# A decoder layer with 32 experts: expert weights in transfers of 1 MB in place of 2 MB

## What was changed

Gate/up's second half is moved in four transfers of 128 rows and down's weights in four of 256 rows, 1 MB each, in place of two of 2 MB. Gate/up's first half stays at two of 2 MB. Each transfer has its own semaphore of arrival, TensorE waits for each on its own, and SyncE waits for each part of the buffer on its own. The semaphores that TensorE raised once for each 2 MB part are replaced by two counters: `gu_used`, raised after each of the eight 128-row blocks of gate/up, and `dn_used`, raised after every second block of down. VectorE and ScalarE wait on the same counters for the end of gate/up and of down.

```diff
--- before.py
+++ after.py
@@ -317,16 +317,18 @@
 
             def weights(e, g, u):
 
-                at = parts[3 if g == 0 and e[1] else g] + 4096 * u
-                dst = sb[:, at:at + 4096]
+                size = 2048 if g else 4096
+                at = parts[3 if g == 0 and e[1] else g] + size * u
+                dst = sb[:, at:at + size]
                 if g < 2:
-                    rows = 512 * g + 256 * u
-                    src = w_gate_up[0, bass.ds(e[0], 1), rows:rows + 256]
+                    n = 128 if g else 256
+                    rows = 512 * g + n * u
+                    src = w_gate_up[0, bass.ds(e[0], 1), rows:rows + n]
                     arrived = f"gu_odd{u}" if g == 0 and e[1] else f"gu_in{2 * g + u}"
                 else:
-                    src = w_down[0, bass.ds(e[0], 1), 512 * u:512 * u + 512]
+                    src = w_down[0, bass.ds(e[0], 1), 256 * u:256 * u + 256]
                     arrived = f"dn_in{u}"
-                k = 2 if g < 2 else 4
+                k = (2, 1, 2)[g]
                 sp.dma_start(dst.rearrange("p (k n) -> p k n", k=k), src.rearrange("a (k p) n -> p k (a n)", p=128)).then_inc(S(arrived), 16)
 
             def bias_row(e):
@@ -346,28 +348,34 @@
             sp.wait_ge(S("attn_rows"), 2)
             sp.wait_ge(S("out"), 16 * 14)
             for g in range(3):
-                for u in range(2):
+                for u in range(4 if g else 2):
                     weights((0, 0), g, u)
             sp.wait_ge(S("moe_zero"), 2)
             bias_row((0, 0))
 
-            used = ["gu_used0", "gu_used1", "gu_used2", "gu_done", "dn_used0", "dn_done"]
-
-            def first_item(e):
-                return sp.value_load(tab[0:1, bass.ds(e + TAB_ST, 1)], min_val=0, max_val=ITEMS - 1)
+            def gu_free(begin, k):
+
+                sp.wait_ge(S("gu_used"), begin * KD + (k + 1))
+
+            def dn_free(begin, u):
+
+                sp.wait_ge(S("dn_used"), begin * 4 + (u + 1))
+
+            def first_item(e, least=0):
+                return sp.value_load(tab[0:1, bass.ds(e + TAB_ST, 1)], min_val=least, max_val=ITEMS - 1)
 
             def part0(e):
 
-                begin = first_item(e[0] - 1)
+                begin = first_item(e[0] - 1, 1)
                 for u in range(2):
-                    sp.wait_ge(S(used[u]), begin)
+                    gu_free(begin, 2 * u + 1)
                     weights(e, 0, u)
 
             def expert(e, other, ahead):
 
 
 
-                begin, before_ = first_item(e[0]), first_item(e[0] - 1)
+                begin, before_ = first_item(e[0], 1), first_item(e[0] - 1)
                 if ahead:
                     before2 = first_item(e[0] - 2)
                     with sp.If(before_ < before2 + 2):
@@ -377,10 +385,12 @@
                         part0(other)
                 sp.wait_ge(S("bias_used"), begin)
                 bias_row(e)
-                for g in (1, 2):
-                    for u in range(2):
-                        sp.wait_ge(S(used[2 * g + u]), begin)
-                        weights(e, g, u)
+                for u in range(4):
+                    gu_free(begin, 4 + u)
+                    weights(e, 1, u)
+                for u in range(4):
+                    dn_free(begin, u)
+                    weights(e, 2, u)
             sp.wait_ge(S("table"), 1)
             sp.wait_ge(S("ybias"), 6)
             weights((1, 1), 0, 0)
@@ -950,15 +960,12 @@
                             pe.wait_ge(S(f"gu_in{k // 2}"), 8 * e + 16)
                         elif k % 2 == 0 and part == 3:
                             pe.wait_ge(S(f"gu_odd{k // 2}"), 8 * e + 8)
-                        elif k % 2 == 0:
-                            pe.wait_ge(S(f"gu_in{k // 2}"), 16 * e + 16)
+                        elif part == 1:
+                            pe.wait_ge(S(f"gu_in{k - 2}"), 16 * e + 16)
                         for q in range(4):
                             at = parts[part] + 2048 * (k % 4) + 512 * q
                             last = mm(outs_[q], xg[:, k, 64 * t:64 * t + m], sb[:, at:at + 512], False, k == KD - 1)
-                        if k == KD - 1:
-                            last.then_inc(S("gu_done"), 1)
-                        elif k % 2 == 1:
-                            last.then_inc(S(f"gu_used{k // 2}"), 1)
+                        last.then_inc(S("gu_used"), 1)
                     with pe.If(odd < 1):
                         for k in range(4):
                             rows(k, 0)
@@ -998,8 +1005,8 @@
                     for k in range(KD):
                         if k in (0, 2):
                             pe.wait_ge(S("h_ev"), 2 * n + 1 + k // 2)
-                        if k % 4 == 0:
-                            pe.wait_ge(S(f"dn_in{k // 4}"), 16 * e + 16)
+                        if k % 2 == 0:
+                            pe.wait_ge(S(f"dn_in{k // 2}"), 16 * e + 16)
                         at = 128 * (k % 4) + 64 * (k // 4)
                         for hf in range(2):
 
@@ -1011,9 +1018,8 @@
                             else:
                                 last = mm(PS[2 + hf][p:p + 64, :], hT[:, at:at + 64], dn_w[:, k, 512 * hf:512 * hf + 512],
                                           k == 0, k == KD - 1)
-                        if k == 3:
-                            last.then_inc(S("dn_used0"), 1)
-                    last.then_inc(S("dn_done"), 1)
+                        if k % 2 == 1:
+                            last.then_inc(S("dn_used"), 1)
                 with pe.If(few < 1):
                     rows(False)
                 with pe.If(few > 0):
@@ -1023,6 +1029,8 @@
             pe.wait_ge(S("moe_zero"), 2)
             pe.wait_ge(S("odd_in"), 16)
             pe.wait_ge(S("table"), 1)
+            pe.nop().then_inc(S("gu_used"), KD)
+            pe.nop().then_inc(S("dn_used"), 4)
             gather(1)
             y_bias(2)
             y_bias(3)
@@ -1283,7 +1291,7 @@
                     copy(hT[:, 256 * hf:256 * hf + 256], PS[4][:, 256 * hf:256 * hf + 256]).then_inc(S("h_ev"), 1)
 
             def y_rows(i, t):
-                act.wait_ge(S("dn_done"), 2 * i + t + 1)
+                act.wait_ge(S("dn_used"), 4 * (2 * i + t) + 8)
                 if t == 0:
                     act.wait_ge(S("combined"), 6 * i + 6)
                 copy(ysb[64 * t:64 * t + 64, 0, :], PS[2][64 * t:64 * t + 64, :])
@@ -1807,7 +1815,7 @@
                 dve.engine_nop().then_inc(S("xg"), 1)
 
             def swiglu(i, t):
-                dve.wait_ge(S("gu_done"), 2 * i + t + 1)
+                dve.wait_ge(S("gu_used"), KD * (2 * i + t) + 2 * KD)
                 ts(gsb_, PS[0][:, :], LIMIT, None, ALU.min).then_inc(S("g_min"), 1)
                 few = is_few(i, t)
                 with dve.If(few < 1):
```

## The computation

```python
logits = xt @ w_router + b_router                 # 320 x 32
top_logit, top_expert = lax.top_k(logits, 4)
gates = softmax(top_logit)
# for each expert e, x = the tokens that chose it:
gu = x @ w_gate_up[e] + b_gate_up[e]              # w_gate_up[e]: 1024 x 2048
gate = minimum(gu[:, :1024], 7.0)
up = clip(gu[:, 1024:], -7.0, 7.0)
h = (up + 1.0) * gate * sigmoid(1.702 * gate)
y = h @ w_down[e] + b_down[e]                     # w_down[e]: 1024 x 1024
# each token: h + sum over its 4 experts of gate * y
```

## Baseline

| what | before |
|---|---|
| median time | 1517.18 us |
| profiled execution, its span | 1517.81 us, 1515.9 us |
| TensorE matmuls busy | 1313.0 us (87%) |
| VectorE busy | 505.0 us (33%) |
| ScalarE busy | 241.0 us (16%) |
| bytes moved by DMA, mean rate | 431.79 MB, 285 GB/s |
| rate in most slices from 568 to 1400 us | 416 to 422 GB/s |
| transfers of gate/up weights, issue to landing | 128 of 2048 KB, 22.4 us |
| transfers of down weights, issue to landing | 64 of 2048 KB, 18.9 us |
| TensorE idle ahead of a bias matmul, for a bias transfer | 86.1 us |

### Its profile

How to read it: one execution, slowest core, us unless ns; L and a number is a source line. 1 busy time by engine, 2 the same in 40 slices (tenths; PEclk the granted TensorE clock), 3 DMA queues, 4 the chain that set the end, 5 groups by cost and what they waited for, 6 DMA issues and landing times.

```text
span 1515.9 us, 20835 instructions
## 1 busy us (share of the span) xinstructions
PE 1313.0 (87%) x6981; PEld 620.1 (41%) x6982; DVE 505.0 (33%) x1104; ACT 241.0 (16%) x545; POOL 63.6 (4%) x74
## 2 busy tenths in 40 slices
PE   4996899997797889677997999577979999999997
PEld 2664565564535334122433343132433443343443
DVE  1246667565515313211223113111321312211323
ACT  1122333332501011000111001000110111010111
POOL 2003110100301000000000000000000000000000
PEclk8998999999898999878999999778999999999999
DMA  8104021110170599999989999999997999999845
GB/s 290 36 26 163 9 55 31 43 51 15 39 298 1 222 387 420 421 420 418 419 328 419 420 417 420 419 421 416 422 421 292 422 399 420 420 420 418 353 180 203
DMA packets 98203, 431.79 MB, mean 285 GB/s; under 512 B 19098, under 2 KB 27605, under 8 KB 65396
## 3 DMA queue, kind: packets, MB, share of 16 engines
q1 hardware_dynamic: 96862, 429.61, 70.3%
q0 software_dynamic: 688, 1.20, 0.3%
q10 hardware_dynamic: 622, 0.59, 0.1%
HBM read 429.51 MB, written 2.23 MB: 285 GB/s over the span
## 4 chain that ended last, share of the span: by engine, by line
PE 65%; DMA 15%; SPq 8%; DVE 4%; issue 3%; ACT 2%; DVEq 2%; ACTq 1%
PE bank L513 61%; DMA arena<-in_b_gate_up_dram 10%; SPq L330 5%; DMA arena<-in_w_gate_up_dram 4%; PE bank L516 4%; SPq L334 1%; SPq L357 1%; DVE arena L1310 1%; ACT arena L1072 1%; DMA arena<-in_w_in_dram 1%; DVE m L1310 1%; DMA arena<-in_conv_w_dram 1%; DVE arena L1313 0%; DVE m L1517 0%; DVEq L1582 0%
## 5 line engine op out<-in xcount | busy, mean ns | idle before, releaser
L513 PE MATMUL bank<-arena 128*32 128x512 f32 (+9 forms) x5768 | 1157.9, 534 | 45.9 <-ACT arena L1072 23.6
L513 PEld LDWEIGHTS bank<-arena 128*64 128x64 f32 (+3 forms) x5768 | 513.0, 153 | 662.7 <-issue 573.8
L1313 DVE TENSOR_SCALAR arena<-bank 128x512 f32<-128x512 f32 (+2 forms) x92 | 62.8, 682 | 709.6 <-PE bank L513 700.4
L1072 ACT ACTIVATE arena<-bank 128x256 f32<-128x256 f32 (+3 forms) x264 | 121.6, 487 | 431.0 <-PE bank L516 228.8
L513 PE MATMUL bank<-arena,cst 1*32 1x512 f32 (+5 forms) x308 | 55.0, 746 | 95.1 <-DMA arena<-in_b_gate_up_dram 86.1
L516 PE MATMUL bank<-cst,arena 128*128 128x128 f32 (+5 forms) x663 | 102.5, 285 | 39.1 <-DMA arena<-in_conv_w_dram 11.8
L1278 ACT ACTIVATE arena<-arena 128x512 f32<-128x512 f32 x36 | 22.7, 630 | 571.5 <-DVE arena L1313 571.5
L516 PEld LDWEIGHTS bank<-cst,arena 128*128 128x128 f32 (+5 forms) x663 | 78.3, 146 | 77.0 <-issue 45.4
L1310 DVE TENSOR_TENSOR arena<-arena,bank 128x512 f32<-128x512 f32 (+1 forms) x135 | 83.8, 679 | 19.4 <-PE bank L513 18.9
L1554 DVE TENSOR_REDUCE s<-arena 128x8 f32<-128x512 f32 x64 | 43.9, 686 | 77.5 <-ACT arena L1203 75.3
L513 PEld LDWEIGHTS bank<-arena,cst 1*32 1x32 f32 (+3 forms) x308 | 10.5, 139 | 127.9 <-issue 124.4
(11 more groups left out here) (175 smaller groups left out, 277.1 us busy)
## 6 DMA issues: line engine op xcount, KB each, us to landing
arena<-in_w_gate_up_dram SPq DMA_DIRECT2D x128, 2048.0 KB, 22.4
arena<-in_w_down_dram SPq DMA_DIRECT2D x64, 2048.0 KB, 18.9
arena<-in_cache_kv_latent_dram SPq DMA_DIRECT2D x64, 128.0 KB, 2.0
arena<-in_w_in_dram SPq DMA_DIRECT2D x2, 2048.0 KB, 19.7
arena<-in_w_out_dram SPq DMA_DIRECT2D x1, 4096.0 KB, 12.8
arena<-in_w_in_dram SPq DMA_DIRECT2D x2, 1344.0 KB, 11.5
arena<-in_w_uq_dram SPq DMA_DIRECT2D x1, 1152.0 KB, 6.9
arena<-in_x_prompt_dram SPq DMA_DIRECT2D x1, 1024.0 KB, 7.2
```

Source lines behind the costliest of these rows:

```text
L513: return pe.matmul(out, lhsT, rhs, start=a, stop=b)
L1072: return act.activation(out, in_, ACT.Copy)
L1313: return dve.tensor_scalar(out, a, s1, s2, op0, op1) if s2 is not None else dve.tensor_scalar(out, a, s1, None, op0)
```

## Expected

The weight stream bounds the expert stage from about 535 to 1137 us, so only places where it runs dry can gain: 1.8 + 1.2 = 3.0 us, from 1517.2 to 1514.2 us, range 1510.5 to 1519.0 us.

## Measured

About level: a run takes 0.15% less time than it did.

The changed kernel takes 1515.33 us (median of 20 runs, 1513.62 to 1517.66), beside 1517.20 us for the kernel before (median of 20 runs beside it). The ratio is 0.9985 with a 95% interval of 0.9978 to 0.9992: a gain of 2.3 us by the ratio, between 1.2 and 3.3.

A forecast was written before the change was run, and what follows sets the result against it.

The forecast's parts named there:

- While the stream is full, finer transfers gain nothing.: Expert stage, about 535 to 1137 us: the same bytes move at the same rate, and waits only move to the next bias row.
- Gate/up's quarters are worth nothing.: Implied for gate/up's second half in 1 MB transfers: the sum counted gains only where down's transfers were awaited.
- The first place: At 531 us, first down transfer issued: with quarters it can go 1.8 us earlier, a gain lasting to the end.
- The longer gaps near 768 and 1168 us: They end when gate/up's first half is freed, which stays at 2 MB, so they give nothing.
- The second place: At 1214 us: 1.2 us of lost transfer is regained, counting because the stream sets the waits at 1267 and 1358 us.
- a fixed cost for each added transfer: On a full queue, a supposed 0.05 us for each of some 100 transfers ahead of 1358 us: 5 us, giving 1519.2 us.

## Afterwards

### Why the prediction was right, and where one of its sizes was off

**The main cause.** The change gains 2.3 us (1.2 to 3.3) because down's first quarter of weights is free 1.7 us sooner than its first half was, at the two places where the weight stream had run dry and was waiting for exactly that buffer. The first of those transfers started 3.69 us after the first down matmul before, and 1.98 us after it in the changed kernel; the stretch from that matmul to the fifth item's bias matmul, which the stream delivers, shrank from 87.81 to 86.06 us. With down's quarters alone it was 85.89 us and the time 0.11% under the kernel before (0.01 to 0.21). With the same 1 MB transfers and the same waits of TensorE, but each pair started only when its 2 MB were free, it was 87.43 us and the time that of the kernel before (ratio 0.9996, 0.9987 to 1.0005). This interval overlaps that of the changed kernel (0.9978 to 0.9992), so it is the stretch and not the time that decides. Of this stretch, the part from the first freed down transfer on took 83.74 to 84.29 us in all six kernels; what differs is when that transfer can start.

**"While the stream is full, finer transfers gain nothing."** Right. Between the 13th and the 23rd item, where TensorE waits about 8 us for a bias row that is queued behind weights in many of the items, ten experts' weights took 303.28 us before and 303.26 us after. TensorE's waits for bias rows add up to 86.1 and 86.5 us: its largest wait, which the change does not touch. That the stream is full "from about 535 us to 1137 us" was read too broadly: two of the profile's slices there have 387 GB/s (531 to 568 us) and 328 GB/s (758 to 796 us), and the prediction itself counts a gap near 768 us. The sum did not use this.

**"Gate/up's quarters are worth nothing."** The prediction implied it, by counting only down. Right: with gate/up's quarters alone the first stretch took 87.68 us and the ratio to the kernel before was 1.0000 (0.9990 to 1.0010).

**"The first place gives 1.8 us."** Right: 1.75 us.

**"The longer gaps near 768 and 1168 us give nothing."** No gain from sooner freeing shows there, but the stretches around them did not stay equal. From the 5th to the 13th item the profile before took 218.89 us and that of the changed kernel 217.91; with each pair started only when its 2 MB were free it was 217.76, so the stretch is shorter without sooner freeing too. At the 8th item, just after TensorE had idled 7.86, 8.24 and 7.41 us for a bias row, the gate/up product took 16.85, 16.25 and 15.50 us in these three profiles, with a mean granted clock of 0.61, 0.67 and 0.75 in the 10 us from its bias matmul. Why the clock came back at different times is open; each is one execution.

**"The second place gives 1.2 us."** This is the term that was mis-sized. The idle part of the stream near 1214 us did vanish (291 GB/s before, 409 after), but the stretch from the 25th to the 28th item's bias matmul shrank by 0.82 us, from 78.63 to 77.81. This size is the less certain one: with gate/up's quarters alone, where no gain was expected, the same stretch took 79.93 us in its one profile. The 0.82 us did go through to the next bias row that the stream sets: from item 28 to item 31 it was 91.10 and 91.09 us. The stream itself recovered what was forecast: in the three steps of 1 us from 4 to 7 us after the down matmul it ran at 131, 156 and 315 GB/s before and at 381, 410 and 401 after, an estimated 1.6 and 0.2 us lost against the 421 GB/s of a full slice. Why only 0.82 us reached the bias row was not found; the windows say when the stream as a whole moved, not when that row did.

**The sum.** 1.75 + 0.82 = 2.6 us, where 3.0 was forecast and 2.3 us (1.2 to 3.3) was measured by the ratio. The two profiles differ by 3.5 us from the first down matmul to the end (988.3 and 984.8); the 0.9 us beyond 2.6 are mainly those between the 5th and the 13th item. The predicted 1514.2 us lies 1.1 us under the measured median of 1515.33.

**"The strongest way to the other side is a fixed cost for each added transfer."** It is not there on a full queue. 40 added transfers left the ten experts at 303.26 us, and 80 added ones, with down's weights moved in eighths of 0.5 MB, at 303.18, against 303.28 us with none. The supposed 0.05 us each would have shown as 2 and 4 us. The Trainium skill, page "DMA: Bandwidth & Descriptors", section "Bandwidth", gives 341 GB/s for a measured transfer of 1 MB and 425 GB/s for one of 16 MB, and advises transfers of at least 1 MB; taken as the rate of a stream of such transfers, that would have made the change a loss. This case's trace has 416 to 421 GB/s in the stage's undisturbed slices with 1 MB transfers, and the same stretch was no longer with 0.5 MB ones. The figures of that page of the Trainium skill are for transfers that GpSimd issues; here SyncE issues them into a queue that holds others, and the 20.3 us from issue to landing are some eight times what 1 MB takes at 420 GB/s.

**Where splitting pays.** The Trainium skill, page "Perfetto Trace Analysis", section "DMA Optimizations", says that splitting DMAs may help where the DMA engines are generally idle. The traces of this case agree in the small, though the engines were busy over most of the stage: splitting gave nothing in the stretches at full rate and 1.75 us and 0.82 us in the two where the rate fell to 166 and 291 GB/s.

### What to carry to other kernels

In this kernel finer transfers helped the saturated stream only where it had run dry and its next transfer waited for a buffer that was being used up. At the first place it gained the time by which the first piece was freed sooner (1.75 us, for 1.71); at the second only 0.82 us, for 1.72, though the stream no longer paused there. So look for the windows with a low rate, ask which buffer was awaited, and split that one alone: here splitting down did all of it. On the full queue of this kernel splitting cost nothing down to 0.5 MB, so the piece could be sized by when it is freed. And to compare two single profiles, compare stretches that the stream sets: a whole stage also holds the differences of TensorE's clock.

### What the runs showed of the hardware that was not expected

- The fixed cost of a transfer does not show on a full queue: ten experts' weights in 303.28 us with no added transfer, 303.26 with 40 and 303.18 with 80, the last with a third of the bytes in pieces of 0.5 MB.
- The start of the expert stage wanders between executions by more than the change is worth: its first down matmul came at 526.68, 527.57, 528.20, 528.33, 528.87 and 529.48 us in six profiles, and the runs of one kernel spread over 1515.09 to 1520.71 us. Distances under a full stream repeat far better: the ten experts took 303.05 to 303.28 us in all six.
- The clock's return after a wait differs between executions by as much as the change gains in a stretch. After an idle time of 7.4 to 8.2 us ahead of the 8th item's bias matmul, the mean granted clock of the next 10 us was 0.61 to 0.75 in six profiles, and the gate/up product there took 15.50 to 16.90 us.
